# Layer 0 of an eight-core RG-LRU kernel: the backward scan over the first half of the tokens moved into the second half's MLP

## The chip, the cores and the metric

The kernel runs on one Trainium2 chip. Eight cores run the same program on different data at once. Each core has its own TensorE (PE), VectorE (DVE), ScalarE (ACT), GpSimd (POOL) and SyncE (SP), its own SBUF and PSUM, and 16 DMA engines. The metric is the device time of the slowest core, in microseconds (us), as the median over runs. Nothing is exchanged between cores.

## The reference

Four layers work on token sequences with 1024 channels. Layers 0 and 3 mix with an RG-LRU: a gated linear recurrence that is run over the tokens in both directions. What is computed there, cut to what matters here:

```python
def rglru_direction(xc, w_a, b_a, w_x, b_x, lam, h0, reverse):
    r = sigmoid(blockdiag(xc, w_a) + b_a)
    ig = sigmoid(blockdiag(xc, w_x) + b_x)
    log_a = (-LRU_C * r) * softplus(-lam)
    a = exp(log_a)
    u = sqrt(-expm1(2.0 * log_a)) * (ig * xc)
    ...                                   # reversed in time if reverse
    h, h_last = linear_recurrence(a, u, h0)   # h[t] = a[t] * h[t-1] + u[t]

def lru_mixer(x, w_in, conv_w, conv_b, ..., w_out, h0):
    gate, rec = split(x @ w_in, 2)
    xc = depthwise_conv(rec, conv_w, 2, 1) + conv_b
    h_f, s_f = rglru_direction(xc, ..., reverse=False)
    h_b, s_b = rglru_direction(xc, ..., reverse=True)
    y = gelu(gate) * (h_f + h_b)
    return y @ w_out, stack([s_f, s_b])

# each layer, with mod = silu(cond) @ w_mod[i] + b_mod[i] split into sh1, sc1, g1, sh2, sc2, g2
out = mixer(x * (1 + sc1) + sh1)
x = layer_norm(ALPHA * x + g1 * out)
f = square(relu((x * (1 + sc2) + sh2) @ w1 + b1)) @ w2 + b2
x = layer_norm(ALPHA * x + g2 * f)
```

## The kernel before

Each core holds 2048 tokens as columns, 1024 channels as C = 8 tiles of 128 partitions. `X` (float32) is the residual stream and `H` (bf16) the modulated input of the products. The tokens are split into two halves of 1024: half 0 and half 1. Every engine's program is written out by hand as one ordered list. Semaphores join the lists, and an engine that waits holds back everything behind it on its list. DMAs are issued from the lists of SP (one queue, strictly in order) and POOL (the weights).

**Products on PE** are made by `unit`: n pairs of 128x128 by 512-column matmuls into one of four PSUM pairs of banks (`PS`, 1024 columns each). `claim` makes a unit wait until the reader of that `PS` tile four units earlier (two units earlier where `narrow` is set) is done. A unit of a 1024-deep product has 16 matmuls, one of the MLP's second product 64.

**Layer 0** has these stages.

1. 16 tiles of the transposed modulation matrix (`wmodT`, 512 KB each) are loaded. DVE multiplies each with silu(cond) and sums (`mod_tile`). `X` comes in, positions are added, and ACT writes `H`.
2. `lru_both` / `lru(0)`: for each channel tile c, PE makes the recurrent and gate products of both halves. ACT copies them out (`rec_out`, `gelu_out`), DVE makes the 5-tap convolution (`taps`) into `XC`, and ACT makes a bf16 copy `XCB` (`conv_copy`). PE multiplies it with the gate blocks (`blocks`), ACT makes tanh (`gate_tanh`), exp and square (`decays`) and the root (`roots`). DVE makes `drive` (u times xc), `guard` (a minimum), and `scans`: a product, the scan itself, for each direction, then forward plus backward, then times gelu. All are 2048 columns wide in layer 0. There is room for this since `X` is written to DRAM (`xsp`) and brought back afterwards.
3. `out_proj`: eight units for half 1, then eight for half 0. After each, DVE adds to `X` (`z_add`), ACT makes bf16 copies of the sum and its square (`squares`), and PE multiplies these with a constant matrix for the mean and variance (`stats`, 4 matmuls). The normalisation of half 1 (`norm`) runs on ACT and DVE while half 0's units are on PE. DVE also multiplies 16 modulation tiles in half 1's part.
4. `mlp`: for half 1 and then half 0, 32 units of the first product (`up`, each read by a relu on ACT and squared on DVE into `HID`) and 8 units of the second (`down`). Half 0's norm runs during half 1's `up`. Eight modulation tiles of layer 0 and 17 of layer 1 are loaded and multiplied during half 1's `up`, 14 during its `down`, 17 during half 0's `up`, by two buffers (`MODBUF`), each reloaded only when DVE has used it.

Layers 1 to 3 (short convolution, pooling, LRU again) are built from the same parts. In layer 3 only half 0 goes on to the MLP, so that there the norm stands alone between the out projection and `up`. The weights (`wstream`, one group of 1 MB in SBUF at a time) go through a ring of three slots filled by POOL.

## Time and profile before

| | us |
|---|---|
| median of three runs | 3034.26 (3032.16 to 3049.0) |
| span of the profiled execution, slowest core (core 5) | 3011.1 |
| spans of the eight cores | 2985.2 to 3011.1 |
| PE busy on core 5 | 2334.4 (78%) |
| DVE busy on core 5 | 1571.4 (52%) |
| ACT busy on core 5 | 1271.5 (42%) |

The profile gives the span from the first to the last instruction of a core, and no time of its own for the whole execution. The 23 us between the span and the median of the runs lie around the program. A share of busy time is a mean over stages with different limits: the slices show DVE full and PE half empty in layer 0's LRU (about 90 to 407 us) and PE full in the MLP stages.

### The profile page before, as it was taken

The page shows a single profiled execution, that of the slowest core. Times are in us where ns is not written, and L with a number is a line of the kernel's source. Part 1 is how long each engine was busy: PE and PEld are TensorE (multiplying, and loading weights), DVE is VectorE, ACT ScalarE, POOL GpSimd, SP SyncE. Part 2 cuts the span into 40 slices and gives each one's busy share as a digit, 9 for nine tenths or more (in the row PEclk, how much of TensorE's full clock was granted, in tenths as well). Part 3 has the DMA queues.
Part 4 walks back from the last instruction along what each step waited for, and adds up shares of the span by engine and source line. Part 5 has one row for each costly group of instructions (what it writes and reads, how often), then busy time and mean ns, then how long its engine had stood idle before and what let it go on. Part 6 is the DMA issues. An engine that isn't in the chain of part 4 may idle for free.

```text
span 3011.1 us, 28123 instructions; the slowest of 8 cores (2985.2 to 3011.1 us)
## 1 busy us (share of the span) xinstructions
PE 2334.4 (78%) x10288; PEld 1018.6 (34%) x10288; DVE 1571.4 (52%) x1766; ACT 1271.5 (42%) x1137; POOL 74.3 (2%) x144
## 2 busy tenths in 40 slices
PE   0645469999999998999999215999998344547995
PEld 0212123444444443444444102444443111212442
DVE  5799976523511855632520786622610776874203
ACT  2677735522323324641322326612321566865312
POOL 0000000000000000000000000000000000000000
PEclk9877768899999999999999658999999667778997
DMA  9510283766844322656653101756743000122332
GB/s 278 168 28 0 38 268 59 187 122 138 172 79 70 56 43 42 133 127 146 159 121 71 28 0 29 172 128 140 169 90 70 9 19 0 28 44 51 74 71 71
DMA packets 52455, 278.68 MB, mean 93 GB/s; under 512 B 5472, under 2 KB 5600, under 8 KB 31456
## 3 DMA queue, kind: packets, MB, share of 16 engines
q0 software_dynamic: 20160, 145.79, 27.9%
q1 hardware_dynamic: 32160, 131.09, 13.0%
q8 instruction: 85, 1.39, 0.2%
q14 instruction: 50, 0.41, 0.0%
HBM read 410.00 MB, written 12.65 MB: 140 GB/s over the span
## 4 chain that ended last, share of the span: by engine, by line
PE 64%; DVE 15%; issue 8%; ACT 8%; DMA 2%; SPq 1%; DVEq 0%; ACTq 0%; POOLq 0%
PE ps L460 62%; PE ps L472 3%; DVE arena L1121 2%; DVE arena L1035 1%; DVE arena L1167 1%; ACT arena L692 1%; DVE arena L1180 1%; DMA arena<-xT 1%; DVE arena L1177 1%; DVE arena L1041 1%; DVE arena L1367 1%; SPq L1496 1%; DMA arena<-wmodT 1%; DVE arena L1154 1%; DVE arena L1357 1%
## 5 line engine op out<-in xcount | busy, mean ns | idle before, releaser
L460 PE MATMUL ps<-arena 128*128 128x512 bf16 x9760 | 2239.4, 392 | 514.8 <-ACT arena L790 300.1
L460 PEld LDWEIGHTS ps<-arena 128*128 128x128 bf16 x9760 | 972.2, 100 | 1764.1 <-issue 737.2
L670 ACT ACTIVATE arena<-arena 128x1024 bf16<-128x1024 f32 x112 | 118.1, 1055 | 840.9 <-DVE arena L1020 840.8
L1020 DVE SCALAR_TENSOR_TENSOR arena<-ps,arena 128x1024 f32<-128x1024 f32 x112 | 143.4, 1282 | 569.5 <-PE ps L460 569.3
L938 DVE SCALAR_TENSOR_TENSOR arena<-arena 128x1024 f32<-128x1024 f32 x192 | 232.7, 1221 | 332.5 <-DMA arena<-wmodT 332.3
L733 ACT ACTIVATE arena<-ps,arena 128x1024 bf16<-128x1024 f32 x224 | 248.6, 1111 | 360.5 <-PE ps L460 360.5
L1068 DVE TENSOR_TENSOR arena<-arena 128x1024 bf16<-128x1024 bf16 x224 | 153.8, 690 | 297.3 <-ACT arena L733 297.2
L472 PE MATMUL ps<-arena 128*128 128x512 bf16 x448 | 125.4, 406 | 123.0 <-ACT arena L671 113.7
L1121 DVE SCALAR_TENSOR_TENSOR arena<-arena 128x1024 f32<-128x1024 f32 (+1 forms) x96 | 157.3, 1639 | 8.1
L1491 POOL DMA_DIRECT2D arena<-wstream x137 | 72.3, 528 | 2846.9 <-PE ps L460 2682.4
L692 ACT ACTIVATE arena<-arena 128x1024 bf16<-128x1024 f32 x88 | 104.7, 1231 | 68.4 <-DVE arena L1041 68.4
L1041 DVE TENSOR_TENSOR arena<-arena 128x1024 f32<-128x1024 f32 x112 | 132.8, 1216 | 0.0
L704 ACT ACTIVATE arena<-arena 128x1024 f32<-128x1024 f32 x104 | 125.8, 1230 | 16.0 <-DVE arena L1041 16.0
L1035 DVE TENSOR_TENSOR arena<-arena 128x1024 f32<-128x1024 f32 x112 | 132.3, 1217 | 0.0
L804 ACT ACTIVATE arena<-ps,arena 128x1024 f32<-128x1024 f32 x112 | 115.2, 1123 | 20.1 <-PE ps L460 20.0
L671 ACT ACTIVATE arena<-arena 128x1024 bf16<-128x1024 f32 x112 | 116.5, 1040 | 0.0
L472 PEld LDWEIGHTS ps<-arena 128*128 128x128 bf16 x448 | 44.1, 101 | 187.6 <-issue 148.7
L1180 DVE TENSOR_TENSOR_SCAN arena<-arena 128x2048 f32<-128x2048 f32 (+2 forms) x24 | 73.4, 3060 | 2.6 <-DVE arena L1167 0.2
L1154 DVE SCALAR_TENSOR_TENSOR arena<-arena 128x1024 f32<-128x1024 f32 (+1 forms) x40 | 64.5, 1646 | 12.8 <-ACT arena L804 12.8
L1167 DVE TENSOR_TENSOR arena<-arena 128x1024 f32<-128x1024 f32 (+1 forms) x40 | 65.8, 1644 | 6.2 <-ACT arena L828 6.2
L774 ACT ACTIVATE arena<-ps 128x1024 f32<-128x1024 f32 x32 | 32.8, 1026 | 78.0 <-PE ps L460 78.0
L814 ACT ACTIVATE arena<-arena 128x1024 f32<-128x1024 f32 (+1 forms) x40 | 61.5, 1576 | 0.3
(123 smaller groups left out, 871.7 us busy)
## 6 DMA issues: line engine op xcount, KB each, us to landing
arena<-wstream POOLq DMA_DIRECT2D x137, 1024.0 KB, 9.5
arena<-wmodT SPq DMA_DIRECT2D x148, 512.0 KB, 6.9
arena<-wmodT SPq DMA_DIRECT2D x11, 2048.0 KB, 20.1
arena<-xT SPq DMA_DIRECT2D x8, 1024.0 KB, 27.8
xsp<-arena SPq DMA_DIRECT2D x8, 1024.0 KB, 27.1
arena<-xsp SPq DMA_DIRECT2D x8, 1024.0 KB, 9.9
yT<-arena SPq DMA_DIRECT2D x8, 512.0 KB, 3.9
arena<-wgates POOLq DMA_DIRECT2D x2, 1024.0 KB, 12.5
```

Source lines behind the costliest of these rows:

```text
L460: ins = e.matmul(PS[p][:, b], lhsT=ws[i], rhs=xs[i][:, b], start=(i == 0), stop=(i == n - 1))
L472: ins = e.matmul(PS[p][:, b], lhsT=ONESM, rhs=src[:, b], start=(mo == 0), stop=(mo == 7))
L670: e.activation(out=zb_of(h, mo), in_=xa, func=AF.Copy)
L692: e.activation(out=H[c][:, half(h)], in_=X[c][:, half(h)], func=AF.Identity, bias=der(l, 'gb1' if first else 'gb2', c), scale=der(l, 'ga1' ...
L704: e.activation(out=xa, in_=xa, func=AF.Identity, bias=der(l, 'xb1', c) if first else V('lnb', ln * 8 + c), scale=V('lng', ln * 8 + c)).the ...
L733: e.activation(out=HID[j], in_=PS[bank['up', l, h, j]], func=AF.Relu, bias=V('b1', l * 32 + j)).then_inc(*relu.up((l, h, j)))
L938: e.scalar_tensor_tensor(out=wm, in0=wm, scalar=1.0, in1=SB, op0=ALU.mult, op1=ALU.mult, accum_out=MODL[l][:, n:n + 1]).then_inc(*modp.up( ...
L1020: e.scalar_tensor_tensor(out=xa, in0=PS[bank[key]], scalar=der(l, 'z1s' if first else 'z2s', mo), in1=xa, op0=ALU.mult, op1=ALU.add).then_ ...
L1035: e.tensor_tensor(out=xa, in0=xa, in1=MEAN, op=ALU.subtract).then_inc(*xn.up((ln, h, c, 0)))
L1041: e.tensor_tensor(out=xa, in0=xa, in1=RSTD, op=ALU.mult).then_inc(*xn.up((ln, h, c)))
L1068: e.tensor_tensor(out=HID[j], in0=HID[j], in1=HID[j], op=ALU.mult).then_inc(*hid.up((l, h, j)))
L1121: e.scalar_tensor_tensor(out=xc3, in0=rp3[:, :, k:k + 256], scalar=w, in1=xc3, op0=ALU.mult, op1=ALU.add).then_inc(*conv.up((q, c, k)))
```

## The change

Layer 0 only. `Pass` can now have directions over different halves. In the LRU stage the forward direction still covers both halves, and the backward direction covers half 1 alone (d = 1 is 1024 wide). What half 0's backward direction will need is written to DRAM for each c by SP: half 0 of `XC` (512 KB), of `XCB` (256 KB), of gelu(gate) (256 KB) and of the forward state (512 KB). The state at the border is kept in `HBT`.

The out projection of half 1 then comes first, with its norm behind it, then half 1's `up`. Among the units of both stand the steps of the new generators `rest` (on ACT and DVE) and `rest_blocks` (PE), which bring back the four pieces of one c at a time and make its backward direction over half 0. The out projection of half 0 stands between half 1's `up` and `down`, and half 0's norm runs during `down`. Which step stands at which unit is set by the tables `REST_PE`, `REST_ACT` and `REST_DVE`.

The modulation tiles move too. Layer 0's tiles 16 to 47 come singly, through 20 places (`MOD0_BUF`). Layer 1 has no tile in half 1's `up` any more and 34 in half 0's, through three buffers, the third of which is `HID[28]` and `HID[29]`. ACT's relu 28 of each such `up` waits for the last tile in the second or third buffer. Only half 0 of `X` goes to DRAM, and `X`, `H` and the loads of `xT` are laid out by halves, half 0 first. The group of LRU output weights is loaded twice.

```diff
+    PASS = [
+        Pass(0, 0, (0, 1), {0: (0, 1), 1: (1,)}, HID_LO + 40960, EXT_LO, HID_LO + 28672,
...
+        Pass(0, 0, (0,), {1: (0,)}, None, X_LO + 2 * 4096, X_LO + 3 * 4096, {1: X_LO + 4 * 4096},
+             [{1: (X_LO, X_LO + 4096)}, {1: (X_LO + 7 * 4096, X_LO + 5 * 4096)}]),
...
-        for _ph, _slots in ((('w1', 1), range(8, 25) if _l == 1 else _w1), (('w2', 1), [k // 2 for k in range(14)]),
-                            (('w1', 0), _w1)):
+        for _ph, _slots in ((('w1', 1), [] if _l == 1 else _w1), (('w2', 1), _down), (('w1', 0), _long if _l == 1 else _w1)):
...
+    REST_PE = {('out', 1): 0, ('up', 1): 1, **{('up', 4 * (c - 1)): c for c in range(2, C)}}
+    REST_ACT = {('out', 1): 2, ('out', 2): 2, ('up', 0): 1, ('up', 1): 2, ('up', 2): 2, ('up', 3): 1}
+    REST_DVE = {('out', 6): 1, ('out', 7): 1, ('up', 0): 2, ('up', 1): 3, ('up', 2): 1, ('up', 4): 2}
+    for _c in range(2, C):
+        _j = 4 * (_c - 1)
+        REST_ACT.update({('up', _j): 2, ('up', _j + 1): 2, ('up', _j + 3): 1})
+        REST_DVE.update({('up', _j + 1): 3, ('up', _j + 2): 1, ('up', _j + 4): 2})
+    REST_DVE['up', 29] = 2
...
+        def rest_blocks(at):
+            if at not in REST_PE:
+                return
+            c = REST_PE[at]
+            e.wait_ge(*bd_in.at(0))
+            for t in (1, 0):
+                if at[0] == 'out' or at[1] < 4:
+                    narrow[0] = 1
+                unit(('bd', 3, 2 + t, c, 0), [BDW[:, (t * 8 + c) * P:(t * 8 + c + 1) * P]], [PASS[3].XCB],
+                     (gate, (3, 2 + t, c, 0)), [xb_in.at(c)])
...
+        def layer0():
+            lru_both(0, take('bd'), lambda: None)
+            out_first(1)
+            flush()
+            up(0, 1, lambda j: rest_blocks(('up', j)))
+            out_first(0)
+            down(0, 1)
+            up(0, 0)
+            down(0, 0)
...
+            for j in range(NJ):
+                steps(later, REST_ACT.get(('up', j), 0))
+                e.wait_ge(*mm.at(('up', 0, 1, j)))
...
+                e.activation(out=HID[j], in_=PS[bank['up', 0, 1, j]], func=AF.Relu,
+                             bias=V('b1', j)).then_inc(*relu.up((0, 1, j)))
+                if 17 <= j <= 24:
+                    steps(first, 1)
...
+        def rest_in(c):
+            p = PASS[3]
+            if c:
+                e.wait_ge(*uin.at((3, c - 1, 1, 0)))
+            else:
+                e.wait_ge(*yrec.at((0, 6, 1)))
+            e.wait_ge(*xc_away.at(c))
+            e.dma_start(out=p.XC, in_=xcsp[rows(c), :]).then_inc(*xc_in.up(c))
+            if c:
+                e.wait_ge(*mm.at(('bd', 3, 2, c - 1, 0)))
+            e.wait_ge(*xb_away.at(c))
+            e.dma_start(out=p.XCB, in_=xbsp[rows(c), :]).then_inc(*xb_in.up(c))
+            if c:
+                e.wait_ge(*yrec.at((0, c - 1, 's', 0)))
+            else:
+                e.wait_ge(*yrec.at((0, 7, 1)))
+            e.wait_ge(*hf_away[c % 2].at(c))
+            e.dma_start(out=HFB, in_=hfsp[rows(c), :]).then_inc(*hf_in.up(c))
+            if c:
+                e.wait_ge(*yrec.at((0, c - 1, 0)))
+            e.wait_ge(*gg_away.at(c))
+            e.dma_start(out=GGB, in_=ggsp[rows(c), :]).then_inc(*gg_in.up(c))
...
+        for c in range(C):
+            for n in (18 + 2 * c, 19 + 2 * c):
+                if n < 24:
+                    e.wait_ge(*modp.at((0, n - 2)))
+                    first_mod(n)
+            if c + 1 < C:
+                conv_away(c + 1)
+            if c == 5:
+                e.wait_ge(*modp.at((0, 23)))
+                first_mod(24)
+            state_away(c)
```

The steps of `rest` on DVE are, for each c: drive, guard, product, scan, sum (forward plus backward), times gelu. On ACT they are: tanh for U, tanh for A, exp, square, root.

ACT's list before, in half 1's `up`. L733 is the relu, L692 and L704 are half 0's and half 1's norm.

```order
L733 ACTIVATE arena<-ps,arena 128x1024 x9
L692 ACTIVATE arena<-arena 128x1024
L733 ACTIVATE arena<-ps,arena 128x1024
L692 ACTIVATE arena<-arena 128x1024
L733 ACTIVATE arena<-ps,arena 128x1024
```

ACT's list now, two rounds of four units from unit 4 on. L908 is the relu, L874 the two tanh, L879 the exp, L886 the square, L889 the root.

```order
L874 ACTIVATE arena<-ps,arena 128x1024 x2
L908 ACTIVATE arena<-ps,arena 128x1024
L879 ACTIVATE arena<-arena 128x1024
L886 ACTIVATE arena<-arena 128x1024
L908 ACTIVATE arena<-ps,arena 128x1024 x2
L889 ACTIVATE arena<-arena 128x1024
L908 ACTIVATE arena<-ps,arena 128x1024
L874 ACTIVATE arena<-ps,arena 128x1024 x2
L908 ACTIVATE arena<-ps,arena 128x1024
```

Five operations of `rest` stand among every four relus, where one norm step per relu stood.

DVE's list now at the same place. L1329 is the square of a relu's result, L1288 the product and L1293 the scan of the tile before, L1297 to L1304 its end, L1278 the drive and L1282, L1284 the guard of the next.

```order
L1329 TENSOR_TENSOR arena<-arena 128x1024 x2
L1288 TENSOR_TENSOR arena<-arena 128x1024
L1293 SCALAR_TENSOR_TENSOR arena<-arena 128x1024
L1329 TENSOR_TENSOR arena<-arena 128x1024
L1297 COPY arena<-arena 128x4
L1300 TENSOR_TENSOR arena<-arena 128x1024
L1304 TENSOR_TENSOR arena<-arena 128x1024
L1278 SCALAR_TENSOR_TENSOR arena<-arena 128x1024
L1329 TENSOR_TENSOR arena<-arena 128x1024
L1282 TENSOR_SCALAR arena<-arena 128x1024
L1284 TENSOR_SCALAR arena<-arena 128x4
```

The drive of a tile stands behind the end of the tile before it, and the guard behind one more square.

SP's list now from the LRU's end on (`wmodT` x15 are layer 0's tiles 33 to 47). Before, only loads of `xsp` and `wmodT` stood here.

```order
L1748 DMA arena<-wmodT 128x1024 x8
L1772 DMA arena<-xcsp 128x1024
L1776 DMA arena<-xbsp 128x1024
L1782 DMA arena<-hfsp 128x1024
L1786 DMA arena<-ggsp 128x1024
L1748 DMA arena<-wmodT 128x1024 x15
L1772 DMA arena<-xcsp 128x1024
L1776 DMA arena<-xbsp 128x1024
L1782 DMA arena<-hfsp 128x1024
L1786 DMA arena<-ggsp 128x1024
```

The piece that PE needs for the next tile (`xbsp`) stands behind the two pieces that end the tile before (`hfsp`, `ggsp`) and behind `xcsp`.

## Rows read from the trace of the kernel before

**Rows 1.** The page: span, and DVE's busy tenths in 40 slices

```profile
span 3011.1 us, 28123 instructions; the slowest of 8 cores (2985.2 to 3011.1 us)
DVE  5799976523511855632520786622610776874203
```

**Rows 2.** DVE by time, LRU of layer 0, core 5: start, us, line, what, idle before

```profile
89.22 0.23 DVE L1134 TENSOR_SCALAR arena<-arena 128x14 f32<-128x14 f32 x1 [9.19 <-ACT arena L774]
...
117.72 0.23 DVE L1134 TENSOR_SCALAR arena<-arena 128x14 f32<-128x14 f32 x1 [6.86 <-ACT arena L774]
...
267.06 4.48 DVE L1154 SCALAR_TENSOR_TENSOR arena<-arena 128x2048 f32<-128x2048 f32 x2
...
278.33 2.35 DVE L1147 TENSOR_SCALAR arena<-arena 128x2048 f32<-128x2048 f32 x2
...
287.85 4.48 DVE L1177 TENSOR_TENSOR_SCAN arena<-arena 128x2048 f32<-128x2048 f32 x1
...
304.37 2.28 DVE L1154 SCALAR_TENSOR_TENSOR arena<-arena 128x2048 f32<-128x2048 f32 x1
...
404.76 2.29 DVE L1196 TENSOR_TENSOR arena<-arena 128x2048 bf16<-128x2048 bf16 x1 [0.17 <-DVE arena L1193]
```

**Rows 3.** Groups by line and form, layer 3's LRU, 2540 to 2690 us

```profile
L1167 DVE TENSOR_TENSOR arena<-arena 128x1024 f32<-128x1024 f32 x14 | 17.1, 1218 | 1.6 <-ACT arena L828 1.6
...
L1180 DVE TENSOR_TENSOR_SCAN arena<-arena 128x1024 f32<-128x1024 f32 x7 | 16.5, 2350 | 0.7
...
L1147 DVE TENSOR_SCALAR arena<-arena 128x1024 f32<-128x1024 f32 x14 | 9.7, 694 | 8.2 <-ACT arena L822 8.2
```

**Rows 4.** ACT by time, one round of layer 0's LRU

```profile
279.63 1.28 ACT L828 ACT_TABLE_LOAD   x1 [3.89 <-DVE arena L1147]
...
290.93 8.15 ACT L804 ACTIVATE arena<-ps,arena 128x1024 f32<-128x1024 f32 x8 [1.25 <-PE ps L460]
...
304.42 1.28 ACT L814 ACT_TABLE_LOAD   x1
```

**Rows 5.** PE by time, core 0, out projection to `down`

```profile
408.84 5.58 PE L460 MATMUL ps<-arena 128*128 128x512 bf16 x18 [26.99 <-DVE arena L1196]
...
427.21 1.03 PE L472 MATMUL ps<-arena 128*128 128x512 bf16 x4
...
431.53 1.03 PE L472 MATMUL ps<-arena 128*128 128x512 bf16 x4
...
456.63 1.87 PE L472 MATMUL ps<-arena 128*128 128x512 bf16 x4 [3.00 <-DVE arena L1027]
458.29 4.35 PE L460 MATMUL ps<-arena 128*128 128x512 bf16 x16
...
630.45 1.03 PE L472 MATMUL ps<-arena 128*128 128x512 bf16 x4
```

**Rows 6.** Layer 3, core 5: last out unit ends (PE), first relu (ACT)

```profile
2723.68 1.03 PE L472 MATMUL ps<-arena 128*128 128x512 bf16 x4
...
2754.28 1.11 ACT L733 ACTIVATE arena<-ps,arena 128x1024 bf16<-128x1024 f32 x1 [0.83 <-PE ps L460]
```

**Rows 7.** ACT by time, layer 3's first pass, one direction of 1024

```profile
2395.43 1.28 ACT L804 ACT_TABLE_LOAD   x1 [1.23 <-PE ps L460]
2396.73 2.12 ACT L804 ACTIVATE arena<-ps,arena 128x1024 f32<-128x1024 f32 x2
...
2402.54 1.23 ACT L814 ACTIVATE arena<-arena 128x1024 f32<-128x1024 f32 x1
```

**Rows 8.** Groups by line and form, half 1's `up`, 500 to 640 us

```profile
L1068 DVE TENSOR_TENSOR arena<-arena 128x1024 bf16<-128x1024 bf16 x31 | 21.2, 690 | 28.3 <-ACT arena L733 28.3
```

**Rows 9.** The page's DMA queues: packets, MB, share of 16 engines' span

```profile
q0 software_dynamic: 20160, 145.79, 27.9%
q1 hardware_dynamic: 32160, 131.09, 13.0%
```

**Rows 10.** The 15 `wmodT` tiles issued from 748 to 822 us, issue to landing

```profile
DMA to landing us min/median/max: 3.4/9.4/12.7
```

More of the change, by code:

```diff
@@ L483, in h_cols @@
         def h_cols(h):
-            return [H[kc][:, half(h)] for kc in range(C)]
+            return H[h]
         def h_need(ln, h):
@@ L517, in out_proj, with up @@
                 flush()
+        def up(l, h, before=lambda j: None):
+            for q in range(8):
+                g = take('k8', 'mlp_w1', l)
+                for jj in range(4):
+                    j = q * 4 + jj
+                    before(j)
+                    if q == 0:
+                        narrow[0] = 1
+                    unit(('up', l, h, j), w8(g, jj), h_cols(h), (relu, (l, h, j)), h_need(2 * l, h))
+                    flush()
+                give(g, ('up', l, h, q * 4 + 3))
@@ L530, in mlp @@
-                for mo in range(C):
-                    g = take('w2', l, mo)
-                    R = RING[slot[g]]
-                    narrow[0] = 1
-                    unit(('down', l, h, mo), [R[:, k * P:(k + 1) * P] for k in range(NJ)], HID, (z, (2 * l + 1, h, mo)),
-                         [hid.at((l, h, k)) for k in range(NJ)])
-                    flush()
-                    pending.append((2 * l + 1, h, mo))
-                    give(g, ('down', l, h, mo))
+                up(l, h)
@@ new lines, in out_first @@
+        def out_first(h):
+            gs = [take('k8', 'lru_w_out'), take('k8', 'lru_w_out')]
+            for mo in range(C):
+                if h == 1:
+                    rest_blocks(('out', mo))
+                narrow[0] = 1
+                unit(('out', 0, h, mo), w8(gs[mo // 4], mo % 4), [y_of(0, k, h) for k in range(C)], (z, (0, h, mo)),
+                     [yrec.at((0, k, h)) for k in range(C)])
+                flush()
+                pending.append((0, h, mo))
+                if mo % 4 == 3:
+                    give(gs[mo // 4], ('out', 0, h, mo))
@@ new lines, in conv_away, with state_away @@
+        def conv_away(c):
+            e.wait_ge(*conv.at((0, c, 4)))
+            e.dma_start(out=xcsp[rows(c), :], in_=PASS[0].XC[:, 0:HT]).then_inc(*xc_away.up(c))
+            e.wait_ge(*xcb.at((0, c)))
+            e.dma_start(out=xbsp[rows(c), :], in_=PASS[0].XCB[:, 0:HT]).then_inc(*xb_away.up(c))
+            e.wait_ge(*gelu.at((0, c, 0)))
+            e.dma_start(out=ggsp[rows(c), :], in_=GST).then_inc(*gg_away.up(c))
+        def state_away(c):
+            e.wait_ge(*scan.at((0, 0, c)))
+            e.dma_start(out=hfsp[rows(c), :], in_=PASS[0].U[c % 2][0][:, 0:HT]).then_inc(*hf_away[c % 2].up(c))
```

508 lines of the change are left out of this document (356 added, 152 removed).

## The prediction, made before the changed kernel ran

> **What bounds the kernel now.** I read the page first [rows 1]. In the slices DVE is full early on and PE is full later. A busy share over the whole span decides nothing, so I split layer 0 in time. In the LRU, DVE works without a break: one round (one channel tile) goes from one drive to the next, 267.06 to 304.37, 37.3 us [rows 2]. The LRU runs from DVE's second convolution (117.72) to the last gelu product (404.76 + 2.29 = 407.0) [rows 2]. Then PE sets the pace. On core 0 an out unit with its statistics takes 4.32 us (427.21 to 431.53), and the statistics behind the first `down` unit start at 630.45 [rows 5]. A `down` unit is 64 matmuls, that is four times the 3.46 us that an out unit has without its 0.86 us of statistics, 13.8 us. So `down` of half 1 starts at 616.6. I sum the change up to that point, then look at `up` of half 0. The sum stands against the span of 3011.1; the 23 us between it and the median are carried along.
>
> **The LRU gets shorter.** Half 0 leaves the backward direction, so six DVE operations per round go from 2048 to 1024 columns. Scan: 4.48 to 2.35 [rows 2, 3], 2.13 saved. Drive, product, sum and gelu product: about 2.29 to 1.22 each [rows 2, 3], 4 x 1.07 = 4.3. Guard: 1.18 (half of 2.35 for two) to 0.69 [rows 2, 3], 0.5. Together 6.9, a round of 30.4.
>
> ACT is close behind. Its chain from guard to guard is now: root's table load to tanh 290.93 - 279.63 = 11.3 [rows 4], less 0.9 for the shorter root, 10.4. From tanh to the exp's table load 13.5 [rows 4]. With six tanh for eight, PE's recurrent units start two tanh earlier, but partly at the low clock: 12. Then load and exp 1.3 + 3.1, square 1.9, guard 1.2: 29.9 in all. DVE still binds, by half a microsecond. I take 30.8 for the five rounds that have nothing else in them.
>
> The start: PE now needs only the last 1024 columns of the last X tile after its landing, not 2048 with two units behind it. The convolution at 89.22 comes 6.8 earlier and that at 117.72 about 8.0 earlier [rows 2]. The tail after the last drive (23.6 before) saves 5.2.
>
> Eight modulation tiles (1.2 each) now stand in the first two rounds, where four stood in the first. One of them must wait. SP's list has tile 22 behind the store of the forward state of c = 1, which waits for that scan, and DVE wants tile 22 right behind the same scan. So DVE stands for issue, store and landing: 5.5, between the 3.4 that a landing takes at least [rows 10] and 3.4 plus a second transfer and its wait, 8.
>
> Sum: start 109.7, rounds 34.6 + 40.5 + 5 x 30.8 = 229.1, tail 18.4. The LRU ends at 357.2 instead of 407.0: **-49.8**, between -43 and -52.
>
> **Out projection of half 1, and its norm alone.** Eight units are 34.5, and the low clock at the start costs 1.7 more (18 matmuls in 5.58 [rows 5]). `rest_blocks` puts two small units (0.87) behind the first. They wait for the bf16 piece of c = 0, which SP issues behind eight tiles of 512 KB. A tile costs 391 us x 0.52/131 = 1.6 of engine time [rows 9]. From the last scan (7 before the end) that makes landing at about 12 after the LRU's end. Tanh then delays out unit 1 to about 15, against 5: +9 to 10. Last out unit at 44.4.
>
> From the last out unit to the first relu, layer 3 shows the same norm standing alone: 2723.68 to 2754.28, **30.6** [rows 6]. Before, this was hidden behind half 0's out units. First relu possible at 75 after the LRU's end.
>
> **`up` of half 1 with `rest` in it.** PE alone needs 32 x 3.46 and 0.87 for each of seven pairs, 113 from here. But the rest's chain closes a loop over four engines, once per four units. I follow it from the start t of PE's pair for tile c.
>
> - ACT: the tanh's table load 1.29, two tanh 2.1, and then exp needs no load [rows 7]. Relu 0 waits for unit 0. If PE has idled, that unit is slow: after 3.00 idle 4 matmuls took 1.87 and 16 took 4.35, against 1.03 and 3.6 [rows 5]. Unit 0 ends at 6.6 and relu 0 at 7.9. Exp and square 2.4, relu 1 at 11.5.
> - DVE: square of relu 0 0.69 [rows 8], product 1.22, scan 2.35 [rows 3], square of relu 1, sum, gelu product, drive: the drive ends at t + 16.4, at full clock t + 14.3.
> - SP: only that drive lets SP issue the `xcsp` and `xbsp` pieces of tile c + 1, right behind `hfsp` and `ggsp` of tile c. The four are 1.5 MB, 4.7 of engine time by the same rate [rows 9], starting 2.3 before the drive's end. So `xbsp` lands 5.8 after it, between 4.5 (an empty queue) and 8 (a weight group in flight, since tiles take 3.4 to 12.7 [rows 10]).
> - PE waits for it before its next pair, with all later units behind.
>
> A round is 16.4 + 5.8 = 22.2, between 18.9 and 24.5, where PE alone needs 14.7. From the first drive (14.6, held by the two banks of `narrow`) to the seventh that is 23.4 + 5 x 22.2, plus 2.5 for norm steps: 151.5. Units 28 to 31 end at **165**, not 113. The scan work itself is small; the wait is for the round trip.
>
> Half 0's out projection follows, 34.5. So `down` starts 75 + 165 + 34.5 = 274.5 after the LRU's end, at 357.2 + 274.5 = 631.7 against 616.6: **+15.1**.
>
> A rule of the Trainium skill speaks against the two table loads of each round. "ScalarE: Activation LUTs", section "What ACT_TABLE_LOAD costs", gives about 2.66 us for a switch, half of it a drain. By that each round would be about 2.7 longer and the whole some 16 more, near 3076. Here a load at 2395.43 is followed by the tanh at 2396.73, 1.3 later [rows 7], and the load at 304.42 starts where the copy before it ends, so the row decides.
>
> **`up` of half 0.** Layer 1's tiles here go from 17 by two buffers to 34 by three. A buffer turns in the landing (9.4 [rows 10]) plus product and issue, some 11.6. Three make 3.9 per tile, 131 for 34. The other end is traffic: 34 x 1.6 and eight weight groups at 840/139 = 6.0 [rows 9] make 102. Relu 28 waits for the last of them and PE reaches it at 102.5 after the first issue. PE itself can run on to 114 before it needs a bank. I take 124 and then 2.5 for the relus: **+12.5**, between 0 and +20. In `down` the second norm and 14 tiles fill neither DVE nor ACT, 0. Pooling's operation split in two is under 1.
>
> **Sum.** -49.8 + (274.5 - 209.6) + 12.5 = +27.6. 3034.3 + 27.6 = 3062; I say 3060.
>
> **Rivals.**
> - *Faster: the rest hides under PE.* If the pieces landed before PE asks, `up` would cost 113, not 165, and the whole would be -49.8 + 13 + 0 to 12.5 = -37 to -24, about 3003. For it: ACT and DVE have work for less than 14.7 per four units. Against it: the drive of tile c, which frees `XC`, ends at t + 14.3 at best, and the landing adds 3.4 at least. It needs both below what the rows show, and it decides from a round of about 17.5 down.
> - *No change.* Rounds at their lower bound (18.9: -20) and no stall on the tiles (-12.5) make 3029; either alone makes 3042 to 3049.
> - *Slower still.* Rounds of 24.5 (+14), tiles at 131 (+7), ACT in front in the LRU (+7): 3088.
> - *The shortening does not come.* If ACT or PE, not DVE, sets the LRU's round at 33, 11 of the 49.8 are lost: 3071, within the forecast's range.
>
> **How the numbers follow.** Slower as forecast, 3050 to 3090: 0.60. No change: 0.23. The rest hidden: 0.17, since my loop has four engines and each duration in it could be shorter in place. Under 0.02 lies the skill's rule of the longer switch, inside the first. The 0.5% bounds, 15 us, are about what a measurement of this kernel can tell from no change. The range, 3012 to 3090, leaves out most of the hidden case and what is above the slower bound.
>
> **What would show it.** Right if in the new profile DVE's LRU round is 30 to 31; the LRU ends near 357; PE idles 4 to 6 us before each pair of small matmuls in half 1's `up`, ended by the load of `xbsp`; `up` lasts 150 to 170; PE stands at the end of half 0's `up` with relu 28 waiting for DVE. Wrong if PE has no gaps in half 1's `up` (then the landing or the loop is shorter), if DVE waits more than 1 us per LRU round for ACT, or if the norm's gap is well under 30.

## The result, and the profile after

The changed kernel takes 3112.6 us (median of 4, 3109.9 to 3117.8), the kernel before 3035.5 (median of 4, 3032.2 to 3049.0). The ratio is 1.0263, 95% interval 1.0244 to 1.0282: slower by 77 us, where 26 were forecast (3060, range to 3090). In some executions the four cores of one die (0 to 3 or 4 to 7), or all eight, run some per cent slower whatever the kernel; later times are of executions without this (where only one was left, it stands without an interval), and of a trace with it only the cores of the other die are read.

The page of the changed kernel, against [rows 1]: span, DVE and granted clock in tenths.

```profile
span 3113.8 us, 28682 instructions; the slowest of 8 cores (3074.2 to 3113.8 us)
DVE  5789674433550464652351388632520576884203
PEclk9777678899899999999999857899999667768998
```

Core 5 is the slowest in both traces, so the account is made there. First, where PE stands in the kernel before, core 5, by time: the statistics (L472) behind the second `down` unit, those behind `down`, and the first of the next `down`.

```profile
643.89 1.03 PE L472 MATMUL ps<-arena 128*128 128x512 bf16 x4
...
736.26 1.03 PE L472 MATMUL ps<-arena 128*128 128x512 bf16 x4
...
872.88 1.03 PE L472 MATMUL ps<-arena 128*128 128x512 bf16 x4
```

The same three places in the changed kernel (L517 are the products, L529 the statistics).

```profile
693.69 1.03 PE L529 MATMUL ps<-arena 128*128 128x512 bf16 x4
...
798.55 1.86 PE L529 MATMUL ps<-arena 128*128 128x512 bf16 x4 [10.55 <-ACT arena L770]
...
947.25 1.03 PE L529 MATMUL ps<-arena 128*128 128x512 bf16 x4
```

| part of the program | forecast | traces of core 5 |
|---|---|---|
| up to the second `down` unit of half 1 | +15.1 | +49.8 |
| rest of that `down` | 0 | +12.5 |
| half 0's `up` and its first `down` units | +12.5 | +12.1 |
| everything behind | 0 | +28.3 |
| sum | +27.6 | +102.7 (3113.8 - 3011.1) |

The first three rows make +74.4 in layer 0. The sum of the traces is larger than the 77 between the medians. Core 5 of the kernel before also ran its out projection and half 1's `up` at a low granted clock (below); on core 0 of the same two traces the first row is +59.9 (630.45 and 690.37). The changed kernel's profiled execution took 3115.1, 1.3 more than its span, so next to nothing lies around the program. The 23 us that the front of this document and the prediction put there are then most likely a difference between executions: the profiled execution of the kernel before was a quicker one than its timed ones. Its own time is not on record.

**The LRU** (DVE, core 5; compare [rows 2]; the forecast was 109.7 for the second convolution and 357.2 for the end):

```profile
114.63 0.23 DVE L1376 TENSOR_SCALAR arena<-arena 128x14 f32<-128x14 f32 x1 [6.98 <-ACT arena L940]
...
177.32 1.23 DVE L1109 SCALAR_TENSOR_TENSOR arena<-arena 128x1024 f32<-128x1024 f32 x1 [5.39 <-DMA arena<-wmodT]
...
221.43 1.35 DVE L1359 TENSOR_SCALAR arena<-arena 128x2048 f32<-128x2048 f32 x1 [0.38 <-DVE arena L1377]
...
252.45 1.35 DVE L1359 TENSOR_SCALAR arena<-arena 128x2048 f32<-128x2048 f32 x1 [0.38 <-DVE arena L1377]
...
362.54 1.23 DVE L1442 TENSOR_TENSOR arena<-arena 128x1024 bf16<-128x1024 bf16 x1 [0.17 <-DVE arena L1439]
```

A round is 31.0 (forecast 30.8), tile 22 stands 5.39 (5.5), and the end is 363.8. The start is late by 4.9. Core 5 ends last here: PE's first out unit starts at 363.91 on it and at 358.7 to 362.1 on the other cores.

**Out projection and norm** (PE, core 5; compare [rows 5, 6]):

```profile
363.91 1.01 PE L517 MATMUL ps<-arena 128*128 128x512 bf16 x2 [21.83 <-DVE arena L1442]
377.12 1.87 PE L517 MATMUL ps<-arena 128*128 128x512 bf16 x4 [12.20 <-DMA arena<-xbsp]
380.77 6.48 PE L517 MATMUL ps<-arena 128*128 128x512 bf16 x16 [1.78 <-ACT arena L874]
...
397.37 4.38 PE L517 MATMUL ps<-arena 128*128 128x512 bf16 x16
...
414.95 1.03 PE L529 MATMUL ps<-arena 128*128 128x512 bf16 x4
...
436.17 5.37 PE L517 MATMUL ps<-arena 128*128 128x512 bf16 x10 [16.03 <-ACT arena L792]
```

ACT by time, from the norm into half 1's `up` (L908 is the relu). The table load at 447.36 is followed by the tanh 1.3 later, as in [rows 7].

```profile
446.25 1.10 ACT L908 ACTIVATE arena<-ps,arena 128x1024 bf16<-128x1024 f32 x1
447.36 1.28 ACT L874 ACT_TABLE_LOAD   x1
448.66 2.12 ACT L874 ACTIVATE arena<-ps,arena 128x1024 f32<-128x1024 f32 x2
```

**Half 1's `up`.** PE, core 5, at five pairs of small matmuls, one for each of tiles 3 to 7 (the merged rows hold the units behind each pair), and SP's issue of the piece that one of them waits for:

```profile
496.50 16.18 PE L517 MATMUL ps<-arena 128*128 128x512 bf16 x68 [11.57 <-DMA arena<-xbsp]
518.20 18.15 PE L517 MATMUL ps<-arena 128*128 128x512 bf16 x68 [5.53 <-DMA arena<-xbsp]
541.90 17.36 PE L517 MATMUL ps<-arena 128*128 128x512 bf16 x68 [5.55 <-DMA arena<-xbsp]
571.51 16.22 PE L517 MATMUL ps<-arena 128*128 128x512 bf16 x68 [12.25 <-DMA arena<-xbsp]
596.54 4.00 PE L517 MATMUL ps<-arena 128*128 128x512 bf16 x9 [8.82 <-DMA arena<-xbsp]
```

```profile
559.74 0.33 SPq L1776 DMA_DIRECT2D arena<-xbsp  x1
```

The wait is where it was foretold, with its cause, but the round is 25.0 on average ((596.54 - 496.50) / 4), not 22.2. With the pair before these (468.33) it is 25.6, and 25.1 to 28.1 by core.

**`down` and half 0's `up`.** DVE, core 5: the first modulation product of half 1's `down`, the second, and the last. Then PE of cores 3 and 0 at the end of half 0's `up`.

```profile
695.75 1.22 DVE L1109 SCALAR_TENSOR_TENSOR arena<-arena 128x1024 f32<-128x1024 f32 x1
...
704.18 1.22 DVE L1109 SCALAR_TENSOR_TENSOR arena<-arena 128x1024 f32<-128x1024 f32 x1 [7.20 <-DMA arena<-wmodT]
...
793.83 1.22 DVE L1109 SCALAR_TENSOR_TENSOR arena<-arena 128x1024 f32<-128x1024 f32 x1 [7.77 <-DMA arena<-wmodT]
...
794.98 1.28 DVE L1194 SCALAR_TENSOR_TENSOR arena<-ps,arena 128x1024 f32<-128x1024 f32 x1
```

```profile
926.93 29.51 PE L517 MATMUL ps<-arena 128*128 128x512 bf16 x128 [23.11 <-ACT arena L831]
```

```profile
916.50 29.63 PE L517 MATMUL ps<-arena 128*128 128x512 bf16 x125 [10.00 <-ACT arena L831]
```

Each `down` unit has two tiles in one buffer, and SP issues the next only when DVE has used the one before. The first product stands behind nine steps of half 0's norm, at 695.75, when PE is in its third unit. The pairs then come one unit late to the end, and the last `z_add` (L1194) stands behind the last tile. PE waits 10.55 for it. L831 is the relu of the later `up` stages. By core PE stands 0 to 23.1 before the last four units of half 0's `up`, where relu 28 waits for the last tiles: 7.2 to 23.1 on cores 0 to 3, under 2.5 on cores 4 to 7.

### The profile page after: what moved, and what is told of

Read it like the earlier page. It is cut to its first block, busy times and chain, and to the rows that moved or that the text cites. A ratio compares the mean times of both kernels' runs of the same rounds, so it can differ in the third digit from the quotient of the medians.

```text
span 3113.8 us, 28682 instructions; the slowest of 8 cores (3074.2 to 3113.8 us)
## 1 busy us (share of the span) xinstructions
PE 2392.2 (77%) x10288; PEld 1030.5 (33%) x10288; DVE 1580.4 (51%) x1838; ACT 1304.3 (42%) x1194; POOL 77.2 (2%) x147
## 4 chain that ended last, share of the span: by engine, by line
PE 63%; DVE 12%; ACT 9%; issue 8%; DMA 5%; SPq 2%; DVEq 0%; ACTq 0%
PE ps L517 61%; PE ps L529 2%; DMA arena<-wmodT 2%; DMA arena<-xbsp 2%; DVE arena L1363 2%; DVE arena L1209 1%; ACT arena L792 1%; DVE arena L1612 1%; SPq L1738 1%; SPq L1810 1%; DVE arena L1215 1%; ACT arena L999 1%; ACT arena L960 1%; DVE arena L1194 1%; DMA arena<-xT 1%
## 5 line engine op out<-in xcount | busy, mean ns | idle before, releaser
L517 PE MATMUL ps<-arena 128*128 128x512 bf16 x9760 | 2298.0, 399 | 547.4 <-ACT arena L960 269.1
L517 PEld LDWEIGHTS ps<-arena 128*128 128x128 bf16 x9760 | 984.9, 102 | 1843.4 <-issue 906.5
L1194 DVE SCALAR_TENSOR_TENSOR arena<-ps,arena 128x1024 f32<-128x1024 f32 x112 | 143.4, 1282 | 609.5 <-PE ps L517 609.5
L831 ACT ACTIVATE arena<-ps,arena 128x1024 bf16<-128x1024 f32 x192 | 213.0, 1112 | 361.5 <-PE ps L517 351.3
L529 PE MATMUL ps<-arena 128*128 128x512 bf16 x448 | 123.3, 400 | 135.5 <-ACT arena L770 128.7
L1363 DVE SCALAR_TENSOR_TENSOR arena<-arena 128x1024 f32<-128x1024 f32 (+1 forms) x96 | 157.3, 1639 | 8.1
L529 PEld LDWEIGHTS ps<-arena 128*128 128x128 bf16 x448 | 43.3, 101 | 199.7 <-issue 157.6
L977 ACT ACTIVATE arena<-ps,arena 128x1024 f32<-128x1024 f32 x96 | 99.1, 1118 | 20.2 <-PE ps L517 20.1
L1329 DVE TENSOR_TENSOR arena<-arena 128x1024 bf16<-128x1024 bf16 x32 | 22.0, 688 | 94.0 <-ACT arena L908 94.0
L1396 DVE SCALAR_TENSOR_TENSOR arena<-arena 128x1024 f32<-128x1024 f32 (+1 forms) x40 | 56.0, 1433 | 17.1 <-ACT arena L977 17.1
L1410 DVE TENSOR_TENSOR arena<-arena 128x1024 f32<-128x1024 f32 (+1 forms) x40 | 57.3, 1432 | 6.8 <-ACT arena L999 6.8
L1423 DVE TENSOR_TENSOR_SCAN arena<-arena 128x1024 f32<-128x1024 f32 (+1 forms) x24 | 56.4, 2349 | 2.9 <-DVE arena L1410 0.6
```

The source lines that it names most:

```text
L517: ins = e.matmul(PS[p][:, b], lhsT=ws[i], rhs=xs[i][:, b], start=(i == 0), stop=(i == n - 1))
L529: ins = e.matmul(PS[p][:, b], lhsT=ONESM, rhs=src[:, b], start=(mo == 0), stop=(mo == 7))
L831: e.activation(out=HID[j], in_=PS[bank['up', l, h, j]], func=AF.Relu, bias=V('b1', l * 32 + j)).then_inc(*relu.up((l, h, j)))
L1194: e.scalar_tensor_tensor(out=xa, in0=PS[bank[key]], scalar=der(l, 'z1s' if first else 'z2s', mo), in1=xa, op0=ALU.mult, op1=ALU.add).then_ ...
L1363: e.scalar_tensor_tensor(out=xc3, in0=rp3[:, :, k:k + 256], scalar=w, in1=xc3, op0=ALU.mult, op1=ALU.add).then_inc(*conv.up((q, c, k)))
```

## The experiments

All are edits of the changed kernel or of one another. They ran on four chips, where the kernel before took 2997 to 3000 us, not 3035. Ratios are to the kernel before on the same chip; a difference of two ratios can be one between two chips. On one of these chips the changed kernel was run again.

### The kernel before, profiled again

> The kernel before, profiled once more. Its first profiled execution had a span of 3011.1 us on the slowest core, while the median of its timed runs is 3035; the changed kernel's own time is only 1.3 us over its span (3115.1 and 3113.8). Theory 1: those 23 us are not around the program but inside it, that is the first profiled execution was one with little low clock, and the usual one loses some 20 us more by units at the low clock in the up stages of layers 1 and 2, as the changed kernel does on core 5 (mean granted clock 0.94 to 0.98 there against 1.00). Then this span is 3025 to 3040 and its up stages show granted clocks under 1.00. Theory 2: the low clock of the later layers belongs to the changed kernel. Then the span is again about 3011 and every up stage behind layer 0 stands at 1.00.

Measured: own time 2998.7, span 2997.2, all cores at a granted clock of 0.90. The windows of core 5 (busy time by engine, granted clock, DMA share, GB/s) in the first trace of the kernel before:

```profile
424.00:564.00 140.00, 137.43 (x523) 56.51 (x522) 94.30 (x123) 68.80 (x65) 3.17 (x6) 0.81 0.52 127
```

in the same execution on core 0:

```profile
424.00:564.00 140.00, 129.52 (x580) 56.48 (x578) 99.42 (x129) 72.08 (x69) 3.70 (x7) 0.98 0.53 145
```

and in the new trace, core 5:

```profile
424.00:564.00 140.00, 129.40 (x579) 56.38 (x578) 98.94 (x129) 73.05 (x70) 3.69 (x7) 0.98 0.53 146
```

On this point theory 1 is right: time less span is 1.5. Its forecast of 3025 to 3040 is not: on this chip the kernel before is quicker. The up stages behind layer 0 stand at 1.00, as theory 2 has it, so this run doesn't show low clock in the kernel before's later layers. It shows that the granted clock of one stage changes with the same program: 0.81 and 0.98, 523 matmuls against 579 in 140 us. That is no matter of the chip alone. In the first trace only cores 4 and 5 have 0.81, and they end at 3008 and 3011; the other six have 0.98 or 0.99 in the same stretch and end at 2985 to 2993. In the new trace all eight have 0.98 to 1.00.

### The changed kernel again

> The changed kernel once more, on the same chip as the next three, since the kernel before alone took 3035 on one chip and 2999 on another. Theory 1: the difference to the kernel before, 77 on the first chip, is mostly waits of fixed length in layer 0 (7 rounds of half 1's up 3 longer than forecast, 13.7 in down, the late start of the LRU), with some 20 from the low clock, so here it is 75 to 100 where the kernel before has less low clock after its LRU. Theory 2: the low clock carries most of it; then the difference swings with the chip by more than 30.

Measured: ratio 1.0326 (1.0296 to 1.0356), 3093.7 and 3098.2. The slowest core is core 0; its PE:

```profile
687.45 1.03 PE L529 MATMUL ps<-arena 128*128 128x512 bf16 x4
...
795.89 1.87 PE L529 MATMUL ps<-arena 128*128 128x512 bf16 x4 [10.66 <-ACT arena L770]
...
928.29 29.75 PE L517 MATMUL ps<-arena 128*128 128x512 bf16 x125 [22.55 <-ACT arena L831]
957.88 1.03 PE L529 MATMUL ps<-arena 128*128 128x512 bf16 x4
```

Against core 0 of the kernel before in its second trace (the three places at 633.67, 726.05 and 862.66, end 2997.2): +53.8, then +16.0, +25.4, and only +4.5 behind layer 0. So here some 95 of 99.7 us arise in layer 0 (theory 1). The +28.3 behind layer 0 on core 5 of the first chip is not the edit's order. From the last place to the end, core 5 before and now, PE has the same 7633 matmuls and is busy 30.1 longer:

```profile
872.88:3011.10 2138.22, 1705.57 (x7633) 750.68 (x7631) 1008.59 (x1205) 843.69 (x783) 54.89 (x104) 0.90 0.36 77
```

```profile
947.25:3113.80 2166.55, 1735.71 (x7633) 758.45 (x7631) 1010.12 (x1205) 846.88 (x791) 54.89 (x104) 0.88 0.35 76
```

Core 0 of that same execution of the changed kernel takes 2138.3 there. In half 0's `up` of layer 0 core 5 has a low clock too, while PE never stands:

```profile
808.00:908.00 100.00, 100.00 (x419) 43.05 (x417) 68.64 (x100) 28.98 (x26) 3.70 (x7) 0.89 0.79 214
```

What grants that clock wasn't tried. It is no plain effect of PE's stand in `down`: core 0 of the changed kernel's second trace stood 10.66 there and had a granted clock of 1.00 from 808 to 908.

### The `xbsp` piece early

```diff
-            if c:
-                e.wait_ge(*mm.at(('bd', 3, 2, c - 1, 0)))
-            e.dma_start(out=p.XCB, in_=xbsp[rows(c), :]).then_inc(*xb_in.up(c))
+            if c == 0:
+                block_in(0)
+            elif c + 1 < C:
+                block_in(c + 1)
...
+        block_in(1)
         for c in range(1, C):
             rest_in(c)
```

(`block_in` holds the wait and the DMA of the removed lines.)

> The changed kernel with one DMA moved in SP's list: the xbsp piece of tile c + 1 is issued as soon as PE has used that of tile c, ahead of hfsp, ggsp and of xcsp of c + 1, which waits for the drive. Theory of the prediction: the round of half 1's up is a loop through that drive, SP's issue, the landing of xbsp and PE's small pair (mean 25.4 us a round, PE idle 5.5 to 12.3 before each pair). With the piece there early, PE has no idle time before its pairs, a round is 14.7 to 18, and up is 50 to 65 us shorter: 3045 to 3065, less if half 1's up then waits for the tanh (two narrow banks) or for xcsp. Rival 1: ACT and DVE, with five and seven more operations in four units, are the loop themselves; rounds stay over 21 and less than 25 us come back (over 3088). Rival 2: the DMAs are slow as such (seven rounds of 1.5 MB plus 1.3 GB-like weight traffic), then xcsp lands late instead and DVE waits for it.

Measured: one execution, 3054.0, against 2999 of the kernel before (about 1.018, where the changed kernel has 1.0326 on another chip), so some 40 to 44 us less, where 50 to 65 were forecast for `up`. That 3054 lies in the forecast's 3045 to 3065 is owed to the quicker chip. PE, core 0, at three pairs:

```profile
482.07 16.99 PE L517 MATMUL ps<-arena 128*128 128x512 bf16 x67 [5.51 <-ACT arena L908]
500.12 14.84 PE L517 MATMUL ps<-arena 128*128 128x512 bf16 x66 [1.06 <-ACT arena L908]
518.17 17.70 PE L517 MATMUL ps<-arena 128*128 128x512 bf16 x67 [3.21 <-ACT arena L908]
```

No pair waits for `xbsp` any more, and a round is 18.05. The first statistics of half 0's out projection come at 589.9 to 595.0 on cores 0 to 3. In the kernel with only the tiles moved (below), on the same chip, they come at 630.4 to 645.7 on the same cores, with a median of 642.9 against 591.9. In the changed kernel's second trace the median of the eight cores is 637.0. So the wait for one DMA, put behind a drive that it doesn't need, cost 45 to 51 us. What is left over 14.7 now waits for the relu (L908), not for a DMA. The Trainium skill, "DMA: Bandwidth & Descriptors", section "Rules for kernel authors", asks to issue a DMA early and to wait for it late. The releasers agree: `xbsp` before each pair in the changed kernel (5.5 to 12.3 us), no `xbsp` here.

### The tiles ahead of the norm in `down`, alone and with the former

```diff
                 z_add(1, 1, mo)
-                steps(second, (9, 4, 4, 0, 0, 0, 0, 0)[mo])
                 mods_in(1, ('w2', 1, mo))
+                steps(second, (9, 4, 4, 0, 0, 0, 0, 0)[mo])
```

> The changed kernel with one thing moved: in half 1's down of layer 0 DVE multiplies the two tiles of a unit ahead of the steps of half 0's norm, not behind them. Theory: each down tile has one buffer, and SP can issue the next only when DVE has used it; the nine norm steps in front of the first product make the pairs run one step late (first product at 695.8, last at 793.8), so that PE stands 10.5 us before the last statistics and then runs half 0's up at a granted clock of 0.92 (about 10 us more, by relus 3.86 apart for 3.45). Taking that away gives 10.5 to 25 us back: 3088 to 3102. Rival: the second norm then comes late in its turn and PE waits for the H tiles of half 0's up instead; nothing is gained (3108 to 3118). If the clock is not bound to the stall, only the 10.5 and some 3 of restart come back (3099), and up of half 0 stays at 0.92.

> Both of these edits. If the two costs are separate, their gains add (3025 to 3050). If the stall in down comes from where the rest ends (a chain of late tiles), e3 alone has most of it and the sum is less than additive. Against the kernel before (3035) the theory expects about equal.

Measured alone: 1.0294 (1.0274 to 1.0314), some 10 us less than the changed kernel's 1.0326, at the lower end of the forecast; the two intervals overlap, and the chips are two. PE, core 0:

```profile
797.55 100.31 PE L517 MATMUL ps<-arena 128*128 128x512 bf16 x455 [0.91 <-ACT arena L831]
913.18 29.29 PE L517 MATMUL ps<-arena 128*128 128x512 bf16 x125 [15.33 <-ACT arena L831]
```

The 10.5 in `down` are gone on cores 0 and 2; on core 1 4.2 are left, and core 3 still stands 12.2. PE stands 7.5 to 18.4 on these four before relu 28 of half 0's `up`, which waits for the last tiles there (the eight cores of the changed kernel's second trace stand 5.3 to 22.6 at that place). SP starts those tiles when PE's last `down` unit ends, stand or no stand, so a stall of PE in between can hide part of the later one; these traces don't settle whether it did. With both edits: 1.0144 (1.0077 to 1.0211); three of four executions lie at 3033.0 to 3036.3. PE's stand in `down` is gone or under 4.5 on all eight cores there, where with `xbsp` early alone it is 9.9 to 10.5 on cores 0 to 3. So the norm steps ahead of the tiles were its cause. ACT, core 0, one round of it (L889 is the root, L1282 DVE's guard):

```profile
513.09 1.28 ACT L889 ACT_TABLE_LOAD   x1 [5.18 <-DVE arena L1282]
...
515.35 1.10 ACT L908 ACTIVATE arena<-ps,arena 128x1024 bf16<-128x1024 f32 x1
```

### The guard ahead of sum, gelu product and drive

```diff
                                     op0=ALU.mult, op1=ALU.add).then_inc(*scan.up((3, 1, c)))
                 yield
+                if c + 1 < C:
+                    guarded(c + 1)
+                    yield
```

(`guarded` holds the guard's two operations, taken out from behind the drive. It stands on the kernel with both edits above.)

> The kernel with xbsp early and the tiles ahead of the norm steps, and in it the rest's guard moved in DVE's list from behind the drive and one more square to right behind the scan of the tile before. Theory: with xbsp early a round is still 18.05, not the 14.7 that PE needs, because ACT's root stands ahead of the relu and waits 4.1 to 5.2 for the guard, which stands behind sum, gelu product, drive and a square. With the guard ahead, the root's wait goes and the round is 15 to 16: 14 to 21 us less than that kernel (1.0144 of the kernel before, so 1.007 to 1.010). Rival: ACT's two table loads and eleven operations are full as they are; rounds stay at 17 or more, and 0 to 7 us come back.

Measured: 1.0027 (0.9997 to 1.0056), 3006.1 to 3012.9, better than the forecast. PE of core 5 runs from unit 1 of half 1's `up` into half 0's out projection in one row of 552 matmuls, 122.36 us. So the relu's wait was ACT's root, in front of it on ACT's list, and the guard, late on DVE's.

### Two early loads in the LRU

```diff
         e.wait_ge(*yrec.at((0, 6, 1)))
+        block_in(0)
+        conv_in(0)
         first_mod(27)
...
-                if n < 24:
+                if n < 22:
...
+            if c == 1:
+                for n in (22, 23):
+                    e.wait_ge(*modp.at((0, n - 2)))
+                    first_mod(n)
             state_away(c)
```

> The changed kernel with two DMAs of layer 0's LRU issued earlier in SP's list and nothing else: tiles 22 and 23 ahead of the store of the forward state of c = 1, and the xbsp and xcsp pieces of c = 0 ahead of the eight tiles 27 to 34. Theory: DVE's 5.4 us stand in the third round goes (0 to 1), so the LRU ends 5 earlier, near 358 on core 5; PE's 12.2 us stand behind the first out unit goes, and with it the slow units behind it, so the last out statistics come 17 to 21 earlier than 419. The rounds of half 1's up stay at 25. Rival: the pieces earlier delay the tiles by as much, and DVE's tile products of the out units hold z_add and PE instead.

Measured: 3075.2 (one execution; 3093.7 and 3098.2 without the edit). PE, core 5:

```profile
359.02 1.01 PE L517 MATMUL ps<-arena 128*128 128x512 bf16 x2 [21.83 <-DVE arena L1442]
361.46 1.86 PE L517 MATMUL ps<-arena 128*128 128x512 bf16 x4 [1.43 <-DMA arena<-xbsp]
```

The same pair in the changed kernel on the same chip, core 5:

```profile
369.03 1.86 PE L517 MATMUL ps<-arena 128*128 128x512 bf16 x4 [9.79 <-DMA arena<-xbsp]
```

The edit stands on the changed kernel alone. Against the changed kernel on this chip, all eight cores: DVE's stand for tile 22 goes from 5.0 to 7.6 down to 1.2 to 4.0, PE's stand for `xbsp` from 9.8 to 14.0 down to at most 1.9. The medians of the start of PE's first out unit are 360.3 and 357.3, those of the last statistics of the out projection 412.7 and 400.7. So the LRU ends 3 earlier and the out projection 12, not 5 and 17 to 21: the forecast started from 419, which is core 5 of the first chip, the latest of its cores and one with more slow units behind the stand. Of the 18 to 23 us between the whole times the rest is not accounted for.

### All of these

> All of these edits together. If they are separate, e6's time less the 17 to 21 of the two early loads: about the time of the kernel before or up to 12 below it (ratio 0.996 to 1.004). If the rest's first tile starting earlier only makes PE idle longer before the norm, 5 to 10 less of that comes (ratio 1.004 to 1.008).

Measured: 0.9997 (0.9984 to 1.0009), 2992.1 to 3002.6. On PE, core 0, half 1's `up` shows no wait at its rounds any more, and only relu 28's wait stands out (5.5 to 16.2 by core):

```profile
430.65 89.62 PE L517 MATMUL ps<-arena 128*128 128x512 bf16 x399 [1.83 <-ACT arena L874]
...
824.00 30.48 PE L517 MATMUL ps<-arena 128*128 128x512 bf16 x125 [15.08 <-ACT arena L831]
```

So the change with its other stalls mended is as fast as the kernel before, as forecast.

### 17 tiles left out

```diff
-    _long = sorted([k for k in range(1, 26)] + [k for k in range(1, 26, 3)])
+    _long = _w1
```

> The changed kernel with 17 of layer 1's 34 tiles in half 0's up neither loaded nor multiplied (their sums are set to zero), all else as it is. It sizes the term for the tiles that the prediction put at 12.5, between 0 and 20. Theory: PE's stand before relu 28, which is 0 to 23 us by core in the changed kernel (median 7), goes on every core, and since the time is that of the slowest core, more than the median comes back: 10 to 20 us (ratio 1.026 to 1.029 where the changed kernel has 1.0326). The 10.5 us in down stay. Rival: the slowest core is slow by its rounds in half 1's up, then less than 8 comes back (over 1.030).

The kernel leaves out 17 of layer 1's 48 modulation tiles: `mod_sum` has 31 sums, the rest are zero; all else is the changed kernel. Measured: 1.0283 (1.0260 to 1.0306), 13 us under the changed kernel (on another chip), within the forecast. The stands before relu 28 are gone on all eight cores, those of 10.3 to 10.9 in `down` are there on all.

### Tiles moved into half 1's `up`

Eight of the 34 go to units 12, 16, 20 and 24 (`_rest`), then one unit later; or four, to 13, 17, 21 and 25. SP issues them in `rest_in`. All three stand on the kernel of "All of these".

```diff
-    _long = sorted([k for k in range(1, 26)] + [k for k in range(1, 26, 3)])
+    _long = sorted([k for k in range(1, 26)] + [1])
+    _rest = [12, 12, 16, 16, 20, 20, 24, 24]
...
+            if c >= 4:
+                for n in (2 * c - 8, 2 * c - 7):
+                    e.wait_ge(*modp.at((0, 47) if n < 2 else (1, n - 2)))
+                    one_mod(1, n, 1 + n % 2)
```

> The kernel with all four edits, and in it eight of layer 1's 34 tiles of half 0's up moved into half 1's up (two each at units 12, 16, 20 and 24, in HID 28 to 31), which leaves 26. Theory: with the rest out of PE's way, what is left of the change's cost is relu 28 of half 0's up, before which PE stands 15 to 16 us because 34 tiles at 3.8 to 4.1 each take longer than PE's units; 26 tiles take 100 to 107, less than the 114 that PE can run on. The 15 come back: ratio 0.993 to 0.997 of the kernel before. Rival: SP's list or the DMA engines are full in half 1's up, so that the eight tiles make the xbsp and xcsp pieces late there; the wait then moves and the ratio stays at 0.998 to 1.004.

> The kernel with eight tiles moved into half 1's up, with each pair multiplied one unit later (units 13, 17, 21, 25, behind the drive). In the kernel with them at 12, 16, 20 and 24 the stand of 15 us in half 0's up was gone, but half 1's up was 15 longer (570 for 555): DVE stood 4.7 to 5.8 for the landing of a tile (12.4 us) with the guard behind it, and ACT's root and PE behind that. Theory: one unit later the tile is there, the guard is in time, and 8 to 15 us come back: ratio 0.994 to 0.997. Rival: with 69% of the DMA engines' time in use in that stage, the rest's pieces themselves come late; then at most 4 come back (0.998 to 1.000).

> The same with four tiles moved and not eight, one each at units 13, 17, 21 and 25, so that 30 stay in half 0's up. Theory: each tile costs 3.8 to 4.1 in half 0's up once PE stands there (15 to 16 for 34), so 30 leave no more than 0 to 3, and four in half 1's up take half of the DMA time of eight there: ratio 0.994 to 0.996. Rival (the DMA engines are the bound over both stages): what is gained in one is lost in the other, 0.998 to 1.000.

Measured: 0.9992 (0.9979 to 1.0005), then **0.9959** (0.9944 to 0.9975), and 0.9969 (0.9958 to 0.9981) with four. The first missed its forecast (0.993 to 0.997), and the wait moved. PE ran through half 0's `up` (a row of 592 matmuls in 127.93 on five cores), but DVE in half 1's `up` waited for a tile, with the guard, the drive and all else behind it (core 0):

```profile
490.87 1.22 DVE L1113 SCALAR_TENSOR_TENSOR arena<-arena 128x1024 f32<-128x1024 f32 x1 [5.81 <-DMA arena<-wmodT]
```

One unit later that is gone, as forecast. In the next kernel (whose products are L519), PE of its slowest core has only this between unit 0 and the end of half 1's `up`:

```profile
460.83 29.51 PE L519 MATMUL ps<-arena 128*128 128x512 bf16 x136 [1.05 <-DMA arena<-xbsp]
491.28 65.25 PE L519 MATMUL ps<-arena 128*128 128x512 bf16 x300 [0.94 <-DMA arena<-xbsp]
```

With four tiles the interval overlaps that of eight, so these two are not told apart. The kernel with eight takes 2984.1 to 2987.0 where the kernel before takes 2994.2 to 2998.7: 12 us or 0.4% faster than the kernel before, small but outside the interval, and by the two ratios some 3.6% faster than the change as it was made. So the change can pay a little, and its list orders cost more than it brought. Whether like edits would help the kernel before was not tried; from 560 to 1000 us, where half 1's `up` ends and its `down` and half 0's `up` lie, PE stands nowhere more than 2.5 us on any core in its two traces.

## Why the prediction was wrong

The direction and the place of the largest cost were right, the size was not: three terms were too small, one was left at 0, and the baseline had two slips. Of the prediction's own signs, the LRU's round, the wait for `xbsp` and the norm's gap came. The LRU's end (363.8 for 357), the length of `up` (184.5 for 150 to 170) and the idle time before the pairs (5.5 to 12.3 for 4 to 6) did not. The largest miss is the round of half 1's `up`. In layer 0 the forecast was +27.6 and core 5 has +74.4, near the 77 between the medians. The misses are the LRU 6.6, the out projection and norm 7.5, half 1's `up` 19.5 and `down` 12.5; some 1 is left, most of it the last statistics of the out projection, which stand behind the first `down` unit. Step by step:

- *LRU, rounds and tail:* right (30.8 to 31.6 for 30.8; the first two 34.6 and 40.1 for 34.6 and 40.5, whose working the prediction doesn't show; tile 22 5.39 for 5.5; from 314.9 to the end 48.9 for 49.2).
- *LRU, start:* wrong, 4.9 late. "The convolution at 89.22 comes 6.8 earlier and that at 117.72 about 8.0": they came 2.2 and 3.1 earlier (87.07 and 114.63). I costed PE's units after the last X tile and took its landing as unchanged; but DVE's last position sum ended at 83.30, 3.3 later than before (79.96), with X in 16 loads for 8. Why its last piece came later wasn't tried.
- *Out projection:* the wait was right (the pair 13.3 behind the LRU's end for 12). The step that failed is "last out unit at 44.4": it came 51.2 behind. Out unit 1 started 17.0 behind the LRU's end for 15, and the other 4.8 are units that ran slow behind the stand (6.48 at 380.77, 4.38 at 397.37, against 3.62 for a row of one unit at full clock; 6.48 is near twice that, the lower level, 1.2 GHz). I had charged a slow start once, 1.7.
- *Norm alone:* right, 31.3 (414.95 to 446.25) for 30.6.
- *`up` of half 1:* mechanism right, "a round is 16.4 + 5.8 = 22.2" mis-sized. From pair to the next issue of `xbsp` it is 17.5 on average (five rounds from 468.33 on), and from issue to the pair 7.8, not 5.8: 5.0 to 11.8. Weights and the rest's other pieces are in flight with it; that they make the spread is likely and wasn't tried. I gave the landing a range of 4.5 to 8 and took 5.8; in a loop that turns six times, what counts is the mean with its tail. The rest of the miss is the first 17.5, where I had 16.4. The stage is 184.5 (446.25 to 630.7, the first `down` unit at 665.2 less 34.5) for 165.
- *The baseline:* I read 630.45 on core 0 as the statistics behind the first `down` unit. They stand behind the second. By that reading `down` began at 602.8 on core 0, and on core 5, whose DVE rows I had used, at 643.89 - 27.7 = 616.2. The two slips cancel to 616.6, by luck. Nor is 616.2 a full-clock baseline: core 5 ran these stages at 0.81.
- *"In `down` the second norm and 14 tiles fill neither DVE nor ACT, 0":* this step failed outright, +12.5, of which 10.55 is one stand of PE. Busy time was the wrong question. With one buffer, a tile's load starts at the product before it, and the norm was put in front of the first product. The rule that I used for the loop of `up` would have told it here.
- *`up` of half 0:* +12.5 forecast, +12.1 measured on core 5. But there it was the low clock (419 matmuls in 100 us, granted 0.89), and on others the wait for relu 28 that I had named, up to 23 us by core. So the match on core 5 is luck. I took one value; the metric takes the slowest core, and leaving 17 tiles out gave back 13.
- *Behind layer 0:* 0 forecast, +28.3 in the two traces of core 5, +4.5 in the others. It is clock, not order (PE busy 30.1 longer with as many matmuls), and no step had it.
- *The 23 us "around the program":* wrong, as told above.

The rival "the rest hides" was judged right for this order: "it needs both below what the rows show". The experiments show that it was one moved DMA and one moved guard away. The Trainium skill, "ScalarE: Activation LUTs", section "What ACT_TABLE_LOAD costs", gives about 2.66 us for a switch of tables. This trace doesn't show it: the load at 447.36 starts where the relu ends (446.25 + 1.10), and the tanh follows 1.3 behind it, so the measurement decides.

## What to carry to other kernels

Where one step per round waits for a DMA, ask what the DMA itself must wait for and what stands in front of it in the queue: here the piece could have been issued a whole round earlier, and that was worth some 45 to 51 us. A tile stream with one buffer is a chain; a block of work put ahead of its first product shifted it to the end here (10.5 us of PE), with DVE far from full. Price a wait on a DMA at the mean of its landings with the stage's own traffic, and at the slowest core where there are eight; and expect that taking one stall away uncovers the next one (with `xbsp` early, PE stood up to 5.5 before a relu instead).

## What the runs showed of the hardware that was not expected

Two cores of eight can have a lower granted clock than the rest in the same execution. In the first trace of the kernel before, from 424 to 564 us, cores 4 and 5 had 0.81 and the other six 0.98 or 0.99; on another chip all eight had 0.98 to 1.00. In the first trace of the changed kernel the same two had 0.92 from 1301 to 1401 us and 0.93 from 1980 to 2080 us, and the other six 1.00. Between chips the kernel before differs by 1.2% (3035 and 2998), about half of what was to be measured; two traces are only compared with care, core by core. What sets this stays open.
